# Norm roots spread from bf16 rows, and a float32 bias added by VectorE, in a two-layer decoder step on eight cores

## What was changed

A norm's root is a column of nine float32 values on 128 positions each. Before, every block of 128 positions is spread by a float32 matmul of the root's column with the identity. Now GpSimd splits the roots into three bf16 parts (27 columns), one bf16 matmul with the identity turns them into 27 rows, ScalarE copies those to SBUF, and one bf16 matmul a block, with a selector of 32 rows that picks the three of the block, spreads them. This is done for the eight norms fed into stages; the norms of the opening and of the ending keep the float32 spread. The gating bias was a bf16 matmul into z's PSUM (two rows, high and low part). Now the float32 row is loaded to all partitions, VectorE adds it to z while it moves z to SBUF, and a second VectorE instruction multiplies by gelu(u). Waits that stood on the multiply's release of PSUM now stand on new semaphores.

```diff
 AP_STEPS = [("ap", ti, k) for ti in range(2) for k in range(0, 10, 2)]
-STEPS_A = SQ_STEPS + ["sqs", None, None, "sums", None, None, None, None, "bcast", "rcopy", None, "aps0", "aps1"] + AP_STEPS
-STEPS_B = SQ_STEPS + [None, None, "sums", None, None, None, None, "bcast", "rcopy", None] + AP_STEPS
-STEPS_F = SQ_STEPS + ["sqs", None, None, "sums", None, None, None, None, "bcast", "rcopy", None] + \
+STEPS_A = SQ_STEPS + ["sqs", None, None, "sums", None, None, "trans", None, "bcast", "rcopy", None, "aps0", "aps1"] + AP_STEPS
+STEPS_B = SQ_STEPS + [None, None, "sums", None, None, "trans", None, "bcast", "rcopy", None] + AP_STEPS
+STEPS_F = SQ_STEPS + ["sqs", None, None, "sums", None, None, "trans", None, "bcast", "rcopy", None] + \
     [("fin", ti, k) for ti in range(2) for k in range(0, 8, 2)] + ["fins"]
...
 
+    rt_t = rstd_t[0:32, 0:64].bitcast(BF16)
     bgs_v = bg_t[:, 0:2, :].rearrange("p a b -> p (a b)").rearrange("p (k n) -> p k n", n=128)
...
 
-    O_GV, O_WM, O_WB, O_BS = 18432, 22528, 24576, 26624
+    O_GV, O_WM, O_WB = 18432, 22528, 24576
     gv_ap = R_t[:, O_GV // 2: O_GV // 2 + 2048].bitcast(F32)
...
     wb_ap = R_t[:, O_WB // 2: O_WB // 2 + 1024].rearrange("p (h t) -> p h t", t=128)
-    bs_ap = R_t[:, O_BS // 2: O_BS // 2 + 1024]
+    bs_ap = E[0][:, 0:1024].rearrange("p (h t) -> p h t", t=128)
     vn4 = R_t[:, 0:8 * 1152].rearrange("p (h n) -> p h n", n=1152)
...
 
+        def spread_rows(out, c):
+            return gemm(out, [(sel_t[:, c:c + 1].to_broadcast([32, 128]), rt_t[:, :])])
         def ada(l, p):
...
                     last.then_inc(full, 1)
+                elif x == "trans":
+                    out, full = single(("trans", s))
+                    e.wait_ge(spl_made, 4 * NI[s] + 4)
+                    e.wait_ge(sel_made, 4)
+                    gemm(out[0:32, 0:128], [(spl_t[:, :], idb_t[:, :])]).then_inc(full, 1)
                 elif x == "bcast":
-                    pp, full = pair(("bcast", s))
-                    e.wait_ge(rs_made, RS0[s] + 1)
-                    for c in range(8):
-                        last = spread(pp[:, c * 128:c * 128 + 128], c)
-                    last.then_inc(full, 1)
+                    e.wait_ge(*bank_read(("trans", s)))
                     if st == 0:
                         out, full = single(("bcast", s))
-                        spread(out[:, 0:128], 8).then_inc(full, 1)
+                        spread_rows(out[:, 0:128], 8).then_inc(full, 1)
+                    pp, full = pair(("bcast", s))
+                    for c in range(8):
+                        last = spread_rows(pp[:, c * 128:c * 128 + 128], c)
+                    last.then_inc(full, 1)
             for l, p in pieces:
...
             else:
-                for hd in (5, 6, 7):
-                    e.wait_ge(*freed(("z", o, hd)))
+                e.wait_ge(zm_made, 8 * SI[o] + 8)
                 if o == "m1A":
-                    e.wait_ge(*bank_read(("z", o, 6)))
-                    e.wait_ge(*bank_read(("z", o, 7)))
+                    e.wait_ge(zs_made, 8)
 
...
                 e.wait_ge(vn_made, 9)
-                gemm(out[:, 0:128], [(ones_bf[:, :], bs_ap[:, hd * 128:hd * 128 + 8].unsqueeze(1).to_broadcast([128, 16, 8]))],
-                     stop=False)
-                gemm(out[:, 0:128], [(vn4[:, hd, 1024:1152], wb_ap[:, hd, :])], start=False).then_inc(full, 1)
+                gemm(out[:, 0:128], [(vn4[:, hd, 1024:1152], wb_ap[:, hd, :])]).then_inc(full, 1)
 
...
                 pp, full = pair(("z", s, hd))
-                for ti in range(2):
-                    o = pp[:, ti * 512:(ti + 1) * 512]
-                    gemm(o, [(ones_bf[:, :], bs_ap[:, hd * 128:(hd + 1) * 128].unsqueeze(1).to_broadcast([128, 4, 128]))], stop=False)
-                    for b in range(4):
-                        jb = ti * 4 + b
-                        last = gemm(o[:, b * 128:(b + 1) * 128], [(vn4[:, hd, jb * 128:(jb + 1) * 128], wm_ap[:, hd, :])],
-                                    start=False, stop=b == 3)
+                for jb in range(8):
+                    last = gemm(pp[:, jb * 128:(jb + 1) * 128], [(vn4[:, hd, jb * 128:(jb + 1) * 128], wm_ap[:, hd, :])])
                 last.then_inc(full, 1)
...
                     samp_squares()
+                elif x == "trans":
+                    bank, free = bank_of(("trans", s))
+                    e.wait_ge(*full_of("ps", ("trans", s)))
+                    if NI[s] == 0:
+                        e.wait_ge(xr_made, 16)
+                        e.wait_ge(hs_made, 1)
+                    else:
+                        e.wait_ge(bw_made, BW0[s])
+                    act(rt_t[:, :], bank[0:32, 0:128], AF.Copy).then_inc(free, 1)
                 elif x == "rcopy":
...
                     if hd >= 3:
-                        e.wait_ge(*freed(("z", s, hd - 3)))
+                        e.wait_ge(zm_made, 8 * SI[s] + hd - 2)
                     else:
...
 
-            def bias_rows():
-                e1 = E[1][:, :].bitcast(BF16)
-                e.wait_ge(bs_in[0], 16)
-                e.wait_ge(bs_in[1], 16)
-                e.wait_ge(bz_made, 1)
-                e.tensor_copy(out=bs_ap[0:1, :], in_=E[0][0:1, 0:D]).then_inc(bsr_made, 1)
-                e.wait_ge(t0_made, 88)
-                e.wait_ge(cf_made, 88)
-                e.tensor_copy(out=e1[32:33, 0:D], in_=E[0][32:33, 0:D]).then_inc(bse_made, 1)
-                e.wait_ge(bse_made, 1)
-                tt(bs_ap[32:33, :], E[0][32:33, 0:D], e1[32:33, 0:D], ALU.subtract).then_inc(bsr_made, 1)
             for jb in range(3):
...
             if st == 0:
-                bias_rows()
+                e.wait_ge(bs_in, 16)
+                e.wait_ge(cf_made, 88)
             v_norm(0)
...
                     e.wait_ge(*bank_read(("u", s, p)))
-                    tt(vn4[:, p, 1024:1152], bank[:, 0:128], Y[p % 3][:, 1024:1152], ALU.mult).then_inc(free, 1)
+                    zs = E[1][:, 1024:1152]
+                    if p > 0:
+                        e.wait_ge(zs_made, p)
+                    tt(v3(zs), v3(bank[:, 0:128]), bs_ap[:, p, 0:8].unsqueeze(1).to_broadcast([128, 16, 8]), ALU.add).then_inc(free, 1)
+                    e.wait_ge(*bank_read(("z", s, p)))
+                    tt(vn4[:, p, 1024:1152], zs, Y[p % 3][:, 1024:1152], ALU.mult).then_inc(zs_made, 1)
                 feed(s, f)
...
                     e.wait_ge(*freed(("u", s, p)))
-                    tt(vn4[:, p, 0:1024], PP[n % 3][:, :], Y[p % 3][:, 0:1024], ALU.mult).then_inc(pp_free[n % 3], 1)
+                    if v0 + p > 0:
+                        e.wait_ge(zm_made, 8 * SI[s] + p)
+                    tt(E[1][:, 0:1024].rearrange("p (b t) -> p b t", t=128), PP[n % 3][:, :].rearrange("p (b t) -> p b t", t=128),
+                       bs_ap[:, p, :].unsqueeze(1).to_broadcast([128, 8, 128]), ALU.add).then_inc(pp_free[n % 3], 1)
+                    e.wait_ge(*freed(("z", s, p)))
+                    tt(vn4[:, p, 0:1024], E[1][:, 0:1024], Y[p % 3][:, 0:1024], ALU.mult).then_inc(zm_made, 1)
                 feed(s, f)
...
 
+        def split(s):
+            n = 4 * NI[s]
+            e.wait_ge(rs_made, RS0[s] + 1)
+            if NI[s] > 0:
+                e.wait_ge(*full_of("ps", ("trans", NORMS[NI[s] - 1])))
+            copy(spl_t[:, 0:9], rs_t[:, :]).then_inc(spl_made, 1)
+            e.wait_ge(spl_made, n + 1)
+            e.tensor_tensor(out=rr_t[:, :], in0=rs_t[:, :], in1=spl_t[:, 0:9], op=ALU.subtract).then_inc(spl_made, 1)
+            e.wait_ge(spl_made, n + 2)
+            copy(spl_t[:, 9:18], rr_t[:, :]).then_inc(spl_made, 1)
+            e.wait_ge(spl_made, n + 3)
+            e.tensor_tensor(out=spl_t[:, 18:27], in0=rr_t[:, :], in1=spl_t[:, 9:18], op=ALU.subtract).then_inc(spl_made, 1)
         def feed(s, f):
...
                     root(("sums", s), 0, 9 if NST[s] == 0 else 8)
+                    split(s)
             for _ in pieces:
...
                 tick()
+            e.memset(spl_t[:, :], 0.0).then_inc(sel_made, 1)
+            copy(idb_t[:, :], id_t[:, :]).then_inc(sel_made, 1)
+            e.wait_ge(sel_made, 2)
+            e.tensor_tensor(out=sel_t[:, :], in0=idb_t[0:32, 0:9], in1=idb_t[0:32, 9:18], op=ALU.add).then_inc(sel_made, 1)
+            e.wait_ge(sel_made, 3)
+            e.tensor_tensor(out=sel_t[:, :], in0=sel_t[:, :], in1=idb_t[0:32, 18:27], op=ALU.add).then_inc(sel_made, 1)
 
...
                 e.wait_ge(cf_made, 88)
-                load(E[0][0:1, 0:D], bs1_d[:, :], bs_in[0])
-                load(E[0][32:33, 0:D], bs1_d[:, :], bs_in[1])
+                load(E[0][:, 0:D], bs1_d[0, :].unsqueeze(0).to_broadcast([128, D]), bs_in)
                 e.wait_ge(osg_made, 1)
```

More of the change, by code:

```diff
@@ L146, in feed @@
                 pl.single(("sums", s))
+            elif x == "trans":
+                pl.single(("trans", s))
             elif x == "bcast":
@@ L411, in build_program @@
     mod_t = sb("mod", [128, 48, 17])
```

(36 more changed lines are left out.)

## The computation

```python
def rmsnorm(x, g):
    y = x * rsqrt(mean(x * x, axis=-1) + EPS)
    return y * g

def spatial_gating(v, w_s, b_s):       # per head, chunks of 128 positions
    z = einsum('hts,bnshd->bnthd', tril(w_s), vp) + b_s.T[None, None, :, :, None]
    return z

def trunk(...):
    for l in range(2):
        h = rmsnorm(x, norm_mix[l]) * (1 + sc1) + sh1
        if l % 2 == 0:
            mix = ...                  # causal pooling and short gated convolution
        else:
            u, v = split(gelu(h @ w_uv1[o]), 2)
            v = rmsnorm(v, g_v1[o])
            mix = (u * spatial_gating(v, w_s1[o], b_s1[o])) @ w_out1[o]
        x = x + g1 * mix
        h = rmsnorm(x, norm_ffn[l]) * (1 + sc2) + sh2
        up = causal_dwconv(h @ ffn_up[l], ...)
        ga, va = split(up, 2)
        x = x + g2 * ((gelu(ga) * va) @ ffn_down[l])
    return rmsnorm(x, norm_final)
```

## Baseline

| | us |
|---|---|
| median of 3 runs | 1526.67 |
| lowest and highest run | 1525.16, 1728.33 |
| the profiled execution | 1526.68 |
| its span on the slowest core (cores: 1515.7 to 1525.1) | 1525.1 |
| TensorE busy | 1428.4 (94%) |
| VectorE busy | 1037.2 (68%) |
| ScalarE busy | 799.7 (52%) |
| GpSimd busy | 339.4 (22%) |
| share of the chain of waits that lies on TensorE | 78% |
| mean granted TensorE clock of the slowest core | 0.980 |

### One profiled run, no edit

One profiled execution on the slowest core, in us unless ns is written; L12 is line 12 of the kernel. 1 busy time (PEld: TensorE's weight loads), 2 busy tenths in 40 slices (PEclk: granted clock), 3 DMA queues, 4 the chain that ended last, 5 costly groups with the idle time before them and its releaser, 6 DMA issues.

```text
span 1525.1 us, 27114 instructions; the slowest of 8 cores (1515.7 to 1525.1 us)
## 1 busy us (share of the span) xinstructions
PE 1428.4 (94%) x9294; PEld 749.6 (49%) x9294; DVE 1037.2 (68%) x1061; ACT 799.7 (52%) x978; POOL 339.4 (22%) x773
## 2 busy tenths in 40 slices
PE   1777997999999999999998999999999999999996
PEld 1444553455555544454456666545555544444444
DVE  1665566667679777758855533666858977867886
ACT  3354155557466546645545515546737764655453
POOL 2211121223233212222213002112223131212120
PEclk9998999999999999999999999999999999999998
DMA  9939638555559545546634733445444444445523
GB/s 213 214 92 165 102 65 139 102 101 105 91 90 164 102 68 97 86 81 106 105 70 70 140 53 61 74 83 95 81 81 80 86 77 73 79 70 126 137 44 111
DMA packets 62251, 151.71 MB, mean 99 GB/s; under 512 B 12962, under 2 KB 27938, under 8 KB 61604
## 3 DMA queue, kind: packets, MB, share of 16 engines
q0 software_dynamic: 33984, 120.34, 47.7%
q1 hardware_dynamic: 28132, 29.64, 6.3%
HBM read 252.42 MB, written 17.85 MB: 177 GB/s over the span
## 4 chain that ended last, share of the span: by engine, by line
PE 78%; DVE 7%; DMA 6%; ACT 4%; issue 4%; POOL 0%; DVEq 0%; ACTq 0%; SPq 0%; POOLq 0%
PE pp L671 72%; PE ps L671 6%; DMA wsl<-w_ada 4%; DVE Y L1389 3%; ACT Y L1062 2%; DVE R L1392 1%; ACT E L1062 1%; DVE Y L1392 1%; DMA xa<-xp 1%; ACT hb L1062 1%; DMA R<-stp 1%; ACT ha L1062 1%; DVE ha L1389 1%; DVE xb L1389 0%; DMA yp<-ha 0%
## 5 line engine op out<-in xcount | busy, mean ns | idle before, releaser
L1389 DVE SCALAR_TENSOR_TENSOR Y<-E,par_t,Y 128x1184 f32<-128x1184 f32 (+1 forms) x368 | 502.0, 1366 | 232.7 <-ACT Y L1062 177.4
L671 PE MATMUL pp<-ha,wsl 128*128 128x512 bf16 (+1 forms) x1840 | 427.5, 383 | 1.8 <-DVE xa L1389 1.0
L671 PE MATMUL pp<-R,wsl 128*128 128x512 bf16 (+2 forms) x1928 | 421.6, 375 | 0.6 <-DVE xb L1389 0.6
L671 PE MATMUL pp<-hb,wsl 128*128 128x512 bf16 x1792 | 405.1, 385 | 12.5 <-DVE xb L1389 8.0
L1062 ACT ACTIVATE E<-pp 128x1024 f32<-128x1024 f32 x192 | 196.4, 1023 | 304.7 <-PE pp L671 298.5
L671 PEld LDWEIGHTS pp<-R,wsl 128*128 128x128 bf16 x1928 | 185.2, 98 | 211.4 <-issue 1.1
L671 PEld LDWEIGHTS pp<-hb,wsl 128*128 128x128 bf16 x1792 | 175.9, 99 | 226.6 <-issue 27.2
L1062 ACT ACTIVATE Y<-E,par_t 128x1184 f32<-128x1184 f32 (+1 forms) x184 | 240.6, 1308 | 87.1 <-DVE E L1392 29.7
L671 PEld LDWEIGHTS pp<-ha,wsl 128*128 128x128 bf16 x1840 | 176.4, 99 | 193.7 <-issue 14.0
L1870 POOL COPY cffn<-E 128x2 f32<-128x2 f32 x176 | 92.5, 526 | 435.7 <-ACT E L1062 435.7
L1392 DVE TENSOR_TENSOR R<-Y 128x1184 bf16<-128x1184 f32 (+1 forms) x86 | 112.2, 1304 | 6.2 <-ACT Y L1062 5.3
(11 more groups left out here) (112 smaller groups left out, 998.1 us busy)
## 6 DMA issues: line engine op xcount, KB each, us to landing
wsl<-ffn_up POOLq DMA_DIRECT2D x88, 512.0 KB, 5.8
wsl<-w_ada POOLq DMA_DIRECT2D x48, 512.0 KB, 8.5
wsl<-ffn_down POOLq DMA_DIRECT2D x32, 448.0 KB, 5.1
wsl<-w_in POOLq DMA_DIRECT2D x16, 512.0 KB, 12.0
wsl<-w_out POOLq DMA_DIRECT2D x16, 512.0 KB, 6.8
wsl<-ffn_down POOLq DMA_DIRECT2D x16, 512.0 KB, 5.4
wsl<-w_uv POOLq DMA_DIRECT2D x16, 512.0 KB, 6.2
o_ffn_s<-E SPq DMA_DIRECT2D x88, 80.0 KB, 4.6
```

The source lines that it names most:

```text
L671: last = e.matmul(out, lhsT=l, rhs=r, start=start and i == 0, stop=stop and i == len(terms) - 1)
L1389: return e.scalar_tensor_tensor(out=out, in0=in0, scalar=scalar, in1=in1, op0=op0, op1=op1)
```

## Forecast, written ahead of the run

The prediction took TensorE to bound the kernel where the change acts: 1526.7 us, less 18.6 us removed from TensorE, plus 8 us lost to VectorE and waits in the norms, gives 1516 us, range 1506 to 1527.

## Timing with the edit

The kernel needs nearly the same time, 0.16% more.

The changed kernel takes 1528.17 us in the median of 18 runs, against 1526.1 us for 18 runs of the kernel before: the ratio is 1.0016, with a 95% interval of 1.0009 to 1.0022. It is 2.1 us slower, and the forecast was 1516 us, in a range of 1506 to 1527. Executions in which some cores ran at a lower granted clock, such as the one of 1728.33 us of the kernel before, are left out of the ratios here, and traces are read on a core that was not so held.

The account below looks back on a forecast made before the run.

Parts of the forecast that it names:

- 18.6 us off TensorE: Whole kernel: norm spreads 10.9 us, sample spreads some 0.6, bias matmuls 6.7, sample ones 0.4, all on the path.
- 5 us back through VectorE in the gating mixers: Head phases of both mixers: one more VectorE pass per head makes it fall behind, PSUM pairs or normed rows come late.
- 3 us back through waits in the norms: Between transposition and spread: TensorE meets the end of the GpSimd and ScalarE chain in some norms, 0.4 us each.
- the norms gave back: Eight norms: bf16 spreads in place of float32 ones save TensorE 10.9 us.
- 1.36 us a norm: Each norm: a float32 spread of 1.84 us gives way to eight bf16 matmuls and a transposition, 0.48 us.
- The bias matmuls' 7.1 us: Gating mixers: 32 bias matmuls of 0.21 us leave TensorE, 6.7 us, and the eight sample ones, 0.4 us.
- The strongest way to the slower side: TensorE waits 2 to 3 us in each of eight norms, VectorE's bunched passes cost 8 us more in mixers: 1534 us.

## Review

### Why the forecast of 1516 us was wrong

The forecast was 18.6 us off TensorE, 5 us back through VectorE in the gating mixers and 3 us back through waits in the norms. Measured: 1528.2 us, 2.1 us more than the kernel before.

**The main cause: two costs of 19 us ate a gain of 17 us.** Read from the traces, TensorE was spared 7.1 us of bias matmuls, some 0.7 us of work in each of eight norms (5.5 us), and 4.7 us in the stretch in which VectorE made the bias rows. Against this stand 8.8 us at one norm, where TensorE stops for the roots' split, and 10.6 us through VectorE's second pass. That gives 2.1 us more, as measured; the sizes come from single traces and from medians, so it is luck that this estimate comes out to the tenth. Without either cost the sign turns: with that one norm put back to float32 spreads the kernel took 1520.6 us, and without the addition 1517.6 us, where the kernel before takes 1526.1 us. Against the forecast, the waits in the norms cost 8.8 us instead of 3, the norms gave back 5.5 us instead of 10.9, the second pass cost 10.6 us instead of 5, and 4.7 us of gain were not in the sum.

**The step that failed in its mechanism is the wait in the norms.** In the norm that is fed into stage m0B (layer 0's mixer, second stream), TensorE stops 6.8 us for the roots' split. In the stop its granted clock falls from 1.00 to 0.50 (from 2.4 to 1.2 GHz), so that the next 5.5 us hold 16 matmuls of 512 columns, which would take 3.5 us at the 0.216 us that each takes at the higher level. That is 8.8 us. With that norm alone put back to float32 spreads, TensorE did not stop there, the clock stayed at 1.00, and the kernel took 7.6 us less than the changed kernel. The forecast's step was that "in some norms TensorE will meet the end of that chain, 0.4 us each, 3 us in all". It counted how long the chain is (root 1.67 us, four small instructions, one copy) and not when it starts. It starts when VectorE, in the order of its own program, comes to the root's first instruction, 4.4 us after TensorE has its sums in m0B, and the change asks for the result two steps earlier than before. In the other norms the chain was in time or late by 0.4 us.

The chain was also longer than counted: beside VectorE instructions with two inputs in SBUF, two of GpSimd's small instructions took 1.26 us each in m0B, and 0.20 us once VectorE was idle. In other norms they took 0.20 us even beside VectorE instructions of 1.28 us, where one of the two inputs was in PSUM (409.57 to 412 us). The Trainium skill, GPSIMD Engine Reference, section Specifications, names this contention with VectorE instructions that have two SBUF inputs; the trace agrees, 1.26 against 0.20 us.

**A norm gives back half of the sum.** The forecast took 1.36 us a norm, from 0.053 us for each bf16 matmul of 128 columns. The spread and the transposition use tiles of 32 rows and of 32 columns between tiles of 128 by 128, and the weight loads stop 0.42 us at such a change of shape. Measured in stage f1A (layer 1's ConvFFN, first stream) by the starts of matmuls: the float32 spread held TensorE 1.78 us (1137.84 to 1139.62); the bf16 one held it 0.65 us (the 512-column matmuls ahead end their turn at 1139.27, the next shape starts at 1139.92), and the eight 128-column matmuls behind it took 0.64 instead of 0.45 us, 0.84 us in all; the transposition took 0.25 us (1131.21 to 1131.46). That leaves 0.69 us a norm, and between the sums of the norms of layer 0's two ConvFFN stages the changed kernel gained 0.66 us. With zeros filling both to 128 by 128 the 0.42 us were gone from the trace; what that does to the kernel's time its runs do not show (ratio 1.0015 [0.9979, 1.0052]). The Trainium skill, TensorEngine Tiling (Array Packing), section Key Properties, states that changing the tiling mode drains TensorE; the trace agrees, 0.42 us of idle weight load ahead of seven of the eight spreads. In the first norm even the 0.69 us were lost: TensorE came earlier to a wait for `w_ada` and waited 5.41 instead of 4.03 us. The norm part alone measured 2.3 us slower in the median (ratio 1.0018 [0.9987, 1.0048]), where the forecast's terms made it 8.5 us faster.

**VectorE's second pass costs 10.6 us, not 5.** The mechanism was right: VectorE falls behind in the second half of the heads and TensorE waits for PSUM. The term was mis-sized. TensorE's waits for the addition came to 5.5 us (2.6 us in the first stream's heads, 2.9 in the second's), those for ScalarE, which waited on VectorE, to 2.6 us (0.4 us in the kernel before), and in the second stream (stage m1B) the clock fell after them to 0.63. Without the addition the kernel took 1517.6 us, 10.6 us less than the changed kernel. In m1B VectorE was busy for 3.7 to 4.0 of every 4 us from 956 to 984 us, so there was no room for another 1.22 us a head.

**A gain was left out.** The change also removed the making of the bias rows, three instructions on one partition and a wait for a memset, 4.55 us in a row on VectorE. TensorE waits later in that stage for the squares, and that wait fell from 4.42 us before to 0.65 us; the kernel with the bias part alone gained 4.7 us in this stretch. With the three instructions cut short in the kernel before, the wait was 2.39 us and the kernel took 1523.4 us, ratio 0.9971 [0.9944, 0.9998].

**What held.** The bias matmuls' 7.1 us did leave TensorE, and the bias part alone ended near the forecast of its terms: 1525.7 us, 0.7 us less than before in the medians (ratio 0.9981 [0.9957, 1.0004]), where 7.1 - 5 = 2.1 us less were forecast. That is luck: a cost of 10.6 us instead of 5 met a gain of 4.7 us that was not counted.

**The strongest way to the slower side** was named as 2 to 3 us of wait in each of eight norms and 8 us in the mixers, 1534 us. Its two parts were the ones that came, but the wait came once and long instead of eight times and short.

### What to carry to other kernels

When a step of a side chain is inserted, find for each place where it runs when its first instruction really starts, on the engine with the fullest queue, and compare that with the new, earlier moment at which the critical engine asks; one bad place of eight cost 8.8 us here where all eight gave at most 5.5. Keeping the old form at that place took 7.6 us off; asking later there was not tried. Price a small matmul by the start of the next matmul of the old shape, not by its columns. And read a diff for what it deletes on the other engines as well: a stretch of 4.55 us on VectorE, most of it on one partition, went with a wait of TensorE that shrank by 3.8 us.

### What was not expected of the hardware

- A matmul with a 128 by 32 or 32 by 128 tile between 128 by 128 ones: 0.42 us of idle weight load ahead of it, but 0.10 us where 128-column matmuls stand ahead. With full tiles the 0.42 us are gone. Another 0.17 us at the second group behind the spread, seen in f0A and f1A alone, stays unexplained.
- GpSimd's instructions on 9 columns: 0.20 us alone and beside VectorE's instructions that read one input from PSUM, up to 1.26 us beside those of 1.2 to 1.3 us with both inputs in SBUF, though they touch other tiles. It goes the other way too: beside GpSimd's masking of 1024 columns, VectorE's instructions of this kind took 2.1 instead of 1.28 us.
- A stop of 6.8 us on TensorE cost about 2 us more in clock behind it: 0.50 granted from 220 to 224 us and 0.85 from 224 to 228. In the kernel with the norm part alone, whose stop was as long, the clock was 0.50 and then 0.65 in the same windows, so this tail is not always the same.
